# The decode state update of an mLSTM layer: one fp32r pass over 128 stacked rows in place of a 32-row float32 product

### What does this kernel compute?

```python
# _mlstm_chunkwise, one chunk (lc = 4 for the decode sequences)
w_dec = jnp.exp(bcum[..., -1] + m - m_new)
w_s = jnp.exp(bcum[..., -1:] - bcum + ic - m_new[..., None])
c_new = w_dec[..., None, None] * c + jnp.einsum('bhs,bhsd,bhse->bhde', w_s, kc, vc)
n_new = w_dec[..., None] * n + jnp.einsum('bhs,bhsd->bhd', w_s, kc)
```

### What does the change do?

The 32 decode rows of keys and values are made four times over, in partition quarters 0 to 3: ScalarE writes xm_d and xc_d with four copies of the 32 columns, and the last group of the key and value projections has 128 output rows. ScalarE rounds both to fp32r (k_parts, v_parts); VectorE puts the remainder, the value less its rounded form, in quarters 2 and 3 of the keys and in quarters 1 and 3 of the values. One fp32r product over 128 rows then sums high and low parts in all four pairings. The zeroing of other sequences' values now writes 128 fp32r rows. The number of PE instructions in the program's loop over b, the PSUM banks and the ring are as before.

```diff
-    put("own_b", bt[:, None] // DS == np.arange(NB)[None, :])
+    put("own_b", np.tile(bt[:, None] // DS == np.arange(NB)[None, :], (4, 1)))
...
-        vb = carve(2, SEQ)
...
-        xm_d = carve(4, NTS)
+        xm_d = carve(4, P, at=PARTS_AT + SEQ)
+        xc_d = carve(4, P, at=PARTS_AT + 2 * SEQ)
...
# PE: key and value projections
                 for i in range(5):
-                    rows = P if i < 4 else NTS
+                    if i == 4:
+                        pe.wait_ge(xc_copies, h * 4 + 4)
...
-                            if v == 0:
-                                a = xp[:, t, 3 + i * P:3 + i * P + P] if i < 4 else xm_d[:, t, :]
+                            if i < 4:
+                                a = xp[:, t, 3 + i * P:3 + i * P + P] if v == 0 else xc[:, t, i * P:i * P + P]
                             else:
-                                a = xc[:, t, i * P:i * P + rows]
-                            last = PE.matmul(ps[0:rows, j % 4, t * P:t * P + P], a, bd[:, 2 if v == 0 else 1, t, :],
+                                a = (xm_d if v == 0 else xc_d)[:, t, :]
+                            last = PE.matmul(ps[:, j % 4, t * P:t * P + P], a, bd[:, 2 if v == 0 else 1, t, :],
...
# PE: the update
-                        PE.matmul(ps[:, t, :], kw[0:NTS, 4, t * P:t * P + P], vb[0:NTS, b % 2, :],
+                        PE.matmul(ps[:, t, :], k_parts[:, t * P:t * P + P], v_own[:, b % 2, :],
                                   start=True, stop=True).then_inc(up_ps, 1)
...
# ACT
-                        S.activation(xm_d[:, t, :], ps[:, b0 + 1, SEQ - HB:HB], ACT.Copy)
+                        S.activation(xm_d[:, t, :].rearrange("p (q c) -> p q c", q=4),
+                                     ps[:, b0 + 1, SEQ - HB:HB].unsqueeze(1).to_broadcast([P, 4, NTS]), ACT.Copy)
...
+                act.wait_ge(xc_ready, h * 4 + 4)
+                for z in range(4):
+                    S.activation(xc_d[:, z, :].rearrange("p (q c) -> p q c", q=4),
+                                 xc[:, z, SEQ:T].unsqueeze(1).to_broadcast([P, 4, NTS]), ACT.Copy).then_inc(xc_copies, 1)
...
+                act.wait_ge(vk_copied, h * 10 + 10)
+                S.activation(k_parts[:, :], kw[:, 4, :], ACT.Copy).then_inc(parts_hi, 1)
+                S.activation(v_parts[:, :], vr[:, 4, :], ACT.Copy).then_inc(parts_hi, 1)
                 act.wait_ge(cf_ps, h + 1)
...
-                    S.activation(vb[0:NTS, b % 2, :], vr[0:NTS, 4, :], ACT.Copy,
-                                 scale=const("own_b", NTS)[:, b:b + 1]).then_inc(vb_ready, 1)
+                    S.activation(v_own[:, b % 2, :], v_parts[:, :].bitcast(F32), ACT.Copy,
+                                 scale=const("own_b")[:, b:b + 1]).then_inc(vb_ready, 1)
...
# DVE, after qwm and ahead of the wait for dn_ps
+                dve.wait_ge(parts_hi, h * 2 + 2)
+                for parts_, of, a, z in ((k_parts, kw, 2 * NTS, P), (v_parts, vr, NTS, 2 * NTS), (v_parts, vr, 3 * NTS, P)):
+                    V.tensor_tensor(parts_[a:z, :], of[a:z, 4, :], parts_[a:z, :].bitcast(F32),
+                                    ALU.subtract).then_inc(parts_split, 1)
```

More of the change, by code:

```diff
@@ L235, in program @@
         cst = sb("cst", [P, CONST.shape[1]])
+        with nc.sbuf_tensor("v_parts", [P, SEQ], F32R) as v_parts:
+            pass
         rms = sb("rms", [P, 2, HB])
@@ L238, in program @@
         tmp_d = sb("tmp_d", [P, 2, NTS])
-        tmp256 = sb("tmp256", [P, 256])
-        ARENA = 29660
+        ARENA = 29916
+        PARTS_AT = 28158
+        with (nc.sbuf_tensor("before_parts", [P, PARTS_AT], F32),
+              nc.sbuf_tensor("k_parts", [P, SEQ], F32R) as k_parts,
+              nc.sbuf_tensor("v_own", [P, 2, SEQ], F32R) as v_own):
+            pass
         with (nc.sbuf_tensor("w_parts", [P, 2, 2, 1024], F32R) as w_parts,
@@ L1395, in program @@
         rden = carve(SEQ)
-        xm_d = carve(4, NTS)
+        xm_d = carve(4, P, at=PARTS_AT + SEQ)
+        xc_d = carve(4, P, at=PARTS_AT + 2 * SEQ)
+        assert top[0] <= PARTS_AT
         AT_ACC = 544 + 8 + 1 + 20 + 20 + 4 + 2 * MH * T + MH * NTS + 4 * XPW
@@ L1403, in program @@
         KS = MHD ** -0.5
+        rd = rms[:, 1, HB - NTS:HB]
         c_stored = [sem(f"c_stored{i}") for i in range(RING)]
@@ L1409, in program @@
          ex_done, sp_ready, dn_ps, h_ps, h_scaled, h_sq, h_ms, h_root, hd_sq, hd_ms, hd_root, hn_ready, y_even, qw_ready, s_ps, s_pre, s_exp, ssp_ready,
-         vb_ready, up_ps, c_new, hd_scaled, hdt_ps, cf_ps, cf_copied, cf_stored, nn_ps, nn_done) = (sem(n) for n in (
+         vb_ready, xc_copies, parts_hi, parts_split, up_ps, c_new, hd_scaled, hdt_ps, cf_ps, cf_copied, cf_stored, nn_ps, nn_done) = (sem(n) for n in (
              "pr_even pr_copied xp_ready conv_init conv_done xc_ready qk_ps qk_copied vk_ps vk_copied sm_ps ex_ready "
              "ex_done sp_ready dn_ps h_ps h_scaled h_sq h_ms h_root hd_sq hd_ms hd_root hn_ready y_even qw_ready s_ps s_pre s_exp ssp_ready "
-             "vb_ready up_ps c_new hd_scaled hdt_ps cf_ps cf_copied cf_stored nn_ps nn_done").split())
+             "vb_ready xc_copies parts_hi parts_split up_ps c_new hd_scaled hdt_ps cf_ps cf_copied cf_stored nn_ps nn_done").split())
         def hchunk(h, k):
@@ L1500, in mlstm_pe @@
                     rows = P if i < 4 else NTS
-                    if r == 2:
+                    if r == 2 or (r, i) == (1, 4):
+                        at = 56 if r == 2 else 36
                         for q in range(4):
-                            last = PE.matmul(ps[32 * q:32 * q + NTS, 2, 56:60], src[0:MH, SEQ:T],
+                            last = PE.matmul(ps[32 * q:32 * q + NTS, 2, at:at + MH], src[0:MH, SEQ:T],
                                              const("ident", MH)[:, 0:MH], start=True, stop=True, skip_group_check=True)
@@ L1680, in mlstm_act @@
             S.activation(wc[:, 0:16], ps[:, 2, 20:36], ACT.Copy, scale=KS)
-            S.activation(wc[0:NTS, 16:20], ps[0:NTS, 2, 36:40], ACT.Copy, scale=KS)
+            S.activation(wc[:, 16:20], ps[:, 2, 36:40], ACT.Copy, scale=KS)
             S.activation(emcol, ps[:, 2, 56:60], ACT.Copy)
@@ L1731, in mlstm_act @@
                 for i in range(5):
-                    rows = P if i < 4 else NTS
                     act.wait_ge(vk_ps, h * 10 + (2 * i + 1))
-                    S.activation(vr[0:rows, i, :], ps[0:rows, (2 * i) % 4, :], ACT.Copy).then_inc(vk_copied, 1)
+                    S.activation(vr[:, i, :], ps[:, (2 * i) % 4, :], ACT.Copy).then_inc(vk_copied, 1)
                     act.wait_ge(vk_ps, h * 10 + (2 * i + 2))
-                    S.activation(kw[0:rows, i, :], ps[0:rows, (2 * i + 1) % 4, :], ACT.Copy,
-                                 scale=wcol[0:rows, i, bass.ds(h, 1)]).then_inc(vk_copied, 1)
+                    S.activation(kw[:, i, :], ps[:, (2 * i + 1) % 4, :], ACT.Copy,
+                                 scale=wcol[:, i, bass.ds(h, 1)]).then_inc(vk_copied, 1)
                 act.wait_ge(s_pre, h + 1)
@@ L1746, in mlstm_act @@
                     last.then_inc(ex_done, 1)
+                act.wait_ge(vk_copied, h * 10 + 10)
+                S.activation(k_parts[:, :], kw[:, 4, :], ACT.Copy).then_inc(parts_hi, 1)
+                S.activation(v_parts[:, :], vr[:, 4, :], ACT.Copy).then_inc(parts_hi, 1)
                 act.wait_ge(cf_ps, h + 1)
                 S.activation(spt, ps[:, 0:4, :], ACT.Copy).then_inc(cf_copied, 1)
-                act.wait_ge(vk_copied, h * 10 + 10)
+                act.wait_ge(parts_split, h * 3 + 3)
                 for b in range(NB):
@@ L1756, in mlstm_act @@
                         act.wait_ge(up_ps, h * 4 * NB + 4 * (b - 1))
-                    S.activation(vb[0:NTS, b % 2, :], vr[0:NTS, 4, :], ACT.Copy,
-                                 scale=const("own_b", NTS)[:, b:b + 1]).then_inc(vb_ready, 1)
+                    S.activation(v_own[:, b % 2, :], v_parts[:, :].bitcast(F32), ACT.Copy,
+                                 scale=const("own_b")[:, b:b + 1]).then_inc(vb_ready, 1)
                 act.wait_ge(hd_ms, h + 1)
-                S.activation(rms[:, 0, 0:NTS], ps[:, 4, 64:64 + NTS], ACT.Sqrt, bias=const("eps")).then_inc(hd_root, 1)
+                S.activation(rd, ps[:, 4, 64:64 + NTS], ACT.Sqrt, bias=const("eps")).then_inc(hd_root, 1)
         def mlstm_dve(dve, link):
@@ L1887, in mlstm_dve @@
                 dve.wait_ge(hd_root, h + 1)
-                link(V.reciprocal(rms[:, 0, 0:NTS], rms[:, 0, 0:NTS]))
-                normalise(rms[:, 0, 0:NTS], SEQ, T).then_inc(hn_ready, 1)
+                link(V.reciprocal(rd, rd))
+                normalise(rd, SEQ, T).then_inc(hn_ready, 1)
                 dve.wait_ge(cf_stored, h * 16 + 16)
@@ L1966, in _ @@
             V.memset(tmp_d[0:1, 1, 0:1], 0.0).then_inc(mods_in, 1)
-            V.memset(tmp256[0:1, 0:1], 0.0).then_inc(hidden, 2)
-            V.memset(tmp256[0:1, 1:2], 0.0).then_inc(w_used, 2)
+            V.memset(tmp_d[0:1, 0, 1:2], 0.0).then_inc(hidden, 2)
```

(1 more changed line is left out.)

### What did one profiled run look like?

How to read it: one execution, slowest core, us unless ns; L and a number is a source line. 1 busy time by engine, 2 the same in 40 slices (tenths; PEclk the granted TensorE clock), 3 DMA queues, 4 the chain that set the end, 5 groups by cost and what they waited for, 6 DMA issues and landing times.

```text
span 3894.0 us, 54942 instructions
## 1 busy us (share of the span) xinstructions
PE 3563.2 (92%) x22546; PEld 2868.4 (74%) x22546; DVE 1200.4 (31%) x2337; ACT 910.1 (23%) x1680; POOL 49.6 (1%) x96
## 2 busy tenths in 40 slices
PE   5779998999899968999989998898999989989997
PEld 2269998878555646899989997655747557379997
DVE  0033332200455431433232333132232322432332
ACT  1122222001334321322132222220201202032221
POOL 0000000000000000000000000000000000000000
PEclk7679999999655578999999999887959879699999
DMA  8962222144100062222222222123142231422221
GB/s 349 408 239 91 76 75 105 51 127 121 42 1 1 1 204 90 76 86 70 83 85 86 80 75 85 44 81 134 52 162 80 81 141 44 165 87 86 79 75 53
DMA packets 74726, 395.97 MB, mean 102 GB/s; under 512 B 9118, under 2 KB 9534, under 8 KB 40930
## 3 DMA queue, kind: packets, MB, share of 16 engines
q1 hardware_dynamic: 65234, 331.50, 24.4%
q0 software_dynamic: 9360, 62.58, 4.2%
HBM read 348.26 MB, written 51.95 MB: 103 GB/s over the span
## 4 chain that ended last, share of the span: by engine, by line
PE 87%; DVE 4%; DMA 4%; ACT 2%; issue 2%; DVEq 0%; SPq 0%; ACTq 0%; POOL 0%; POOLq 0%
PE ps L488 41%; PE ps L1536 6%; PE ps L1637 5%; PE ps L981 4%; DMA ring<-in_ada_dram 4%; PE ps L1659 3%; PE ps L856 3%; PE ps L919 3%; PE ps L997 2%; PE ps L1014 2%; PE ps L1122 2%; PE ps L1609 1%; PE ps L398 1%; PE ps L1630 1%; PE ps L1547 1%
## 5 line engine op out<-in xcount | busy, mean ns | idle before, releaser
L488 PE MATMUL ps<-h_hi,w_parts 128*128 128x272 f32 x8448 | 1421.9, 290 | 63.0 <-DVE h_lo L449 30.4
L488 PEld LDWEIGHTS ps<-h_hi,w_parts 128*128 128x128 f32 x8448 | 1199.9, 190 | 69.5 <-issue 40.6
L488 PE MATMUL ps<-h_lo,w_parts 128*128 128x272 f32 x4224 | 876.3, 289 | 0.0
L488 PEld LDWEIGHTS ps<-h_lo,w_parts 128*128 128x128 f32 x4224 | 668.9, 190 | 0.0
L510 DVE TENSOR_TENSOR w_parts<-ring,w_parts 128x1024 fp32r<-128x1024 f32 (+2 forms) x304 | 329.6, 1085 | 1058.0 <-ACT w_parts L499 1058.0
L499 ACT ACTIVATE w_parts<-ring 128x1024 fp32r<-128x1024 f32 (+2 forms) x304 | 287.6, 947 | 1167.4 <-PE ps L488 1167.4
L1536 PE MATMUL ps<-u,ring 128*128 128x272 f32 x1024 | 242.8, 401 | 21.4 <-issue 20.8
L1536 PEld LDWEIGHTS ps<-u,ring 128*128 128x128 f32 x1024 | 199.1, 195 | 64.8 <-issue 22.8
L1637 PE MATMUL ps<-arena 32*128 32x512 f32 x256 | 202.2, 957 | 0.1
L981 PE MATMUL ps<-arena 64*128 64x31 f32 (+4 forms) x384 | 181.6, 616 | 3.3 <-DVE arena L1280 1.9
L1637 PEld LDWEIGHTS ps<-arena 32*128 32x128 f32 x256 | 71.0, 291 | 132.9 <-issue 87.0
(11 more groups left out here) (332 smaller groups left out, 3028.1 us busy)
## 6 DMA issues: line engine op xcount, KB each, us to landing
ring<-in_ffn_in_dram SPq DMA_DIRECT2D x88, 1024.0 KB, 4.9
ring<-in_ada_dram SPq DMA_DIRECT2D x72, 1024.0 KB, 7.8
ring<-in_ffn_out_dram SPq DMA_DIRECT2D x64, 704.0 KB, 4.1
ring<-in_state_c_dram SPq DMA_DIRECT2D x32, 1024.0 KB, 4.9
out_c_out_dram<-ring POOLq DMA_DIRECT2D x32, 1024.0 KB, 4.2
ring<-in_ml_in_dram SPq DMA_DIRECT2D x16, 1024.0 KB, 4.8
arena<-in_sel_pages_dram SPq DMA_DIRECT2D x40, 256.0 KB, 3.1
ring<-in_qkv_dram SPq DMA_DIRECT2D x8, 1024.0 KB, 4.9
```

What stands on the lines that cost most here:

```text
L488: ins = PE.matmul(dst[hf], a, xs[:, hf * HB:hf * HB + HB], start=first and at == 0, stop=last and at == 2)
```

### How long did it take before?

| what | value |
|---|---|
| median of three runs | 3888.37 us (3880.6 to 3895.4) |
| the profiled execution's span | 3894.0 us |
| PE busy | 3563.2 us, 92% |
| DVE busy, ACT busy | 1200.4 us, 910.1 us |
| chain that ended last, L1637 and L1630 (stretch 2440 to 2690 us) | 20.0% and 5.2% |
| granted TensorE clock, 2560 to 2580 us | 1.00 |
| granted clock, 2600 to 2620, 2620 to 2640, 2640 to 2660 us | 0.67, 0.50, 0.50 |
| DMA share and rate, 2620 to 2640 us | 0.77, 299 GB/s |

### Did it help?

Run time went down by 2.6%.

| | before | after |
|---|---|---|
| median | 3885.81 us (3880.6 to 3895.4, 4 runs) | 3788.51 us (3784.61 to 3790.68, 4 runs) |
| profiled span | 3894.0 us | 3782.8 us |
| TensorE busy | 3563.2 us | 3390.4 us |
| decode loop of a head, from the first query product to the product behind the loop (L1642 before, L1653 after) | 65.3, 65.1, 65.1, 65.1 us | 41.2, 42.3, 42.3, 42.0 us |

The ratio is 0.9743, with a 95% interval of 0.9725 to 0.9762: 97.3 us less by the medians. The four loops add up to 260.6 us before and 167.8 us after, 92.8 us less. The two profiled spans differ by 111.2 us, more than the medians.

The account below looks back on a forecast made before the run. TensorE was taken to bound the decode loop; afterwards VectorE's 36 us plus 2 to 3 us of waiting give about 38.5 us a head, 99 us saved over four heads. With copies and clock, net about 104 us: 3784 us, range 3757 to 3815.

Parts of the forecast that it names:

- TensorE sets the time, at half clock in six of the eight sequences: Decode loop before: four update tiles take 3.63 us in two sequences, 7.12 us in six; about 63 us a head.
- One tile takes 0.21 to 0.43 us in one pass: Decode update after the change: 512 columns take 0.21 to 0.43 us, four tiles 0.9 to 1.7 us.
- VectorE paces the loop with 3.3 us a sequence: Decode loop after: VectorE's four adds take 3.2 to 3.3 us, eight times; with normalisation 36 us a head.
- The other term of VectorE's sum: Fourth sequence of the decode loop: reciprocal 3.35 us and twice 2.8 us of normalisation, entered as 9.2 us a head.
- 2 to 3 us of waiting for a store and reload: Last decode sequences: store lands after 4.2 us, reload takes as long; 2 to 3 us wait added a head.
- the forecast of 25 us a head: Decode loop of a head falls to about 38.5 us, 25 us less than before; 99 us for four heads.
- The copies cost perhaps 1 us a head: Ahead of the query and key copies: four copies of xc_d cost perhaps 1 us a head.
- The clock comes back earlier for the output projection, 2 to 3 us a head: Output projection: less TensorE work may bring the clock back earlier, saving 2 to 3 us a head.
- The strongest way to the other side: Decode loop: each sequence still waits 9 us for its chunk, plus added copies: 3893 us; slower given 0.01.

### Why the prediction held, and which steps of it missed

The forecast was 3784 us within 3757 to 3815 us; 3788.51 us was measured, 97.3 us less than before, where about 104 were forecast. The main cause of the gain is that TensorE no longer sets the pace of the loop over the eight decode sequences. With four passes, four tiles of a sequence took 3.63 us at full clock and 7.12 us at half clock; with one pass they take 1.14 and 2.07 us, and VectorE's adds (2.72 us for four) and the state's transfers set the loop. With one fp32r pass over 32 rows alone, and neither stacking nor low parts, the kernel took 3791.75 us: 94.9 us less than before (3886.63), of 97 us in all, with the clock at half from 2600 to 2640 us, and 0.61 over the first head's loop against 0.57 before.

- "TensorE sets the time, at half clock in six of the eight sequences": right for the kernel before. The half clock, though, was taken as a fixed condition, and passes as the only lever. It was a property of the 32-row product. With all four float32 passes kept and only the contraction spread over 128 stacked rows, the kernel took 3806.8 us, and the tiles took 3.63 us in seven of the eight sequences (6.18 us in the one behind VectorE's normalisation, for which TensorE had stood idle 5.26 us); cut back to 32 rows with all else kept, it took 3886.97 us, and 7.12 us came back. So the change held two remedies, worth 94.9 and 79.8 us alone and about 97 us together. They don't add up: the second leaves TensorE setting the pace at full clock, 4.63 us a sequence with the query product, and behind the first VectorE and the state's transfers set the loop, whatever the clock. The prediction did not see the second, and came out right about the total without it. The Trainium skill's "TensorE: Matmul & The Clock Gate" (Part 1: The HAM clock gate) says that a hardware monitor sets the clock by how busy the array has recently been. The traces agree only in part. In the kernel before, TensorE was granted 1.00 over the loop's first 9.20 us and 0.50 after that, though it was busy for 52.16 us of the 52.20 us from 2608.30 us on; with four passes over 128 rows it was busy for all of the first 13.90 us and granted 1.00 throughout. Busy time alone does not tell these two apart; the rows that the product spans do.
- "One tile takes 0.21 to 0.43 us in one pass": right for the distance from tile to tile. Behind the first, the tiles of a sequence start 0.23 us apart at full clock where nothing holds them, and 0.43 us apart at half clock. But a whole group took 1.14 us in the chain at full clock and 2.07 us at half, where 0.9 to 1.7 us were forecast: its first and last product take longer than that distance. The Trainium skill's "FP8 and Floating Point Precision" (TensorE Precision Notes) says that true FP32 takes four passes through the array. The distances agree, 1.71 us against 0.43 us at half clock; for whole groups it is 3.63 us against 1.14 us, a factor of 3.2.
- "VectorE paces the loop with 3.3 us a sequence": too large. The 3.21 us of four adds in the kernel before already held TensorE's pace; free of it they take 2.72 us, or 2.63 us a sequence in the chain. Over eight sequences that is 5.4 us a head less than the term said (8 x 0.67). The kernel before had shown it, with 2.72 us for the four adds behind the normalisation. The other term of VectorE's sum, 9.2 us for the reciprocal and the normalisation, is not what its parts give (3.35 and twice 2.8 make 8.95 us); 9.4 us was measured.
- "2 to 3 us of waiting for a store and reload": too small. The store of sequence 3 and the reload for sequence 7 (5.47 and 6.60 us) leave VectorE idle for 6.62 us. The step that missed was to take 4.2 us for each, the median landing time of the stores in the less crowded loop of the kernel before; stores now take 5.9 us. Moving VectorE's 9.4 us of normalisation behind sequence 3's adds, so that its store leaves earlier, brought the four loops from 167.8 to 150.0 us, and loading half of each chunk for sequences 4 to 7 brought them to 150.3 us. The adds were put too large by 5.4 us and the wait too small by about 4 us, with opposite signs; that the forecast of 25 us a head came so near the measured 23.2 us (92.8 / 4) is in part luck.
- "The copies cost perhaps 1 us a head": it was nothing. From the first projection to the prompt's state product the first head takes 107.81 us before and 107.84 us after.
- "The clock comes back earlier for the output projection, 2 to 3 us a head": hardly. That projection takes 32.6 us before and 32.0 us after in the second and third heads, and 32.4 us in both kernels in the first. TensorE now idles while it waits for the reload, the query product behind that wait takes 1.94 us instead of 1.00, and the projection still begins at the low level (0.50 from 2630 to 2633 us).

The strongest way to the other side, that every sequence would still wait 9 us for its chunk, did not come: the transfers ran at 304 GB/s over the loop, against 201 GB/s before.

### What carries over to other kernels?

Where a trace shows a busy TensorE at the low clock, ask first which of its matmuls leave most of the array's rows unused. Filling the rows, even with copies whose partners are zero, took a 32-row float32 product here from 7.12 to 3.63 us for four tiles without touching its passes, and stacking high and low parts fills them to a purpose. When a dominant engine is cut, take the durations of the engines behind it free of its pace, and follow each buffer once round its ring: the time of the store, of the reload, and of whatever delays the store.

### What did the runs show of the hardware?

- The granted clock depended on the rows that a product spans, not on busy time alone. In the loop with a 32-row float32 product TensorE was busy 20.00 us of 20.00 us at a clock of 0.50 (1.2 GHz); with 128 rows, otherwise the same loop, it was busy 14.74 to 18.61 us of 20.00 us at 0.84 to 0.93, gaps included, and 13.90 us of 13.90 us at 1.00 at the loop's start, where the 32-row loop had fallen to 0.50 after about 9 us. With 128 rows the clock fell too behind an idle stretch: after 5.26 us without work it was 0.59 over the next 6.1 us.
- How many of the moving rows held values made no difference in the two cases tried: 4 non-zero rows of 128 in a tile gave 3808.82 us, 16 gave 3806.8 us.
- At the same clock the rows cost nothing: four float32 tiles of 128 x 512 take 3.63 us over 32 rows and over 128.
- Crowded transfers stretch each other: a 1 MB store of the state took 4.2 us from issue to landing (median) in the slow loop, 5.9 us in the faster one, and 8.3 us with the normalisation moved by one sequence. One and the same store, that of sequence 3 in the first head, took 5.47 us in the changed kernel and 11.02 us when it went out beside the store of sequence 2.
